# Expert items of 32 rows in four column groups in place of 64 rows in two

### What is the reference?

```python
N_EXPERTS = 32; TOP_K = 4; D_EXPERT = 1024; SWIGLU_LIMIT = 7.0; SWIGLU_ALPHA = 1.702

logits = h2 @ w_router + b_router            # 256 x 32
vals, idx = lax.top_k(logits, TOP_K)         # each token picks 4 of 32 experts
gate = softmax(vals)
def expert_block(xb, e):                     # the rows that picked expert e
    up = xb @ w_up[e] + b_up[e]              # 1024 -> 2048
    glu, lin = split(up, 2)
    glu = minimum(glu, LIMIT); lin = clip(lin, -LIMIT, LIMIT)
    act = glu * sigmoid(ALPHA * glu) * (lin + 1.0)
    return act @ w_down[e] + b_down[e]       # 1024 -> 1024
out[token] += gate * expert_block(...)       # 1024 (token, expert) pairs in all
```

### Which lines change?

An item holds 32 rows. The 128 partitions are cut into four column groups (GROUPS), and each matmul of the projections covers 256 columns (WIDE) in place of 512. The first half of the activation still goes to SBUF; the second is clamped and multiplied in its bank of PSUM. The next item's bias matmuls wait for that item's rows first. The making of the item list is rewritten for more blocks for each expert (8 in place of 4).

```diff
-CAP = 64
+CAP = 32
+GROUPS = 128 // CAP
+WIDE = 1024 // GROUPS
 BLOCKS = S // CAP
 OVER = BLOCKS * E
 ITEMS = E + S * TOPK // CAP
...
-            for b in range(1, BLOCKS):
-                dve.tensor_copy(gx[:, :, E * b:E * b + E], gx[:, :, 0:E])
+            dve.tensor_copy(gx[:, :, E:E * BLOCKS].rearrange("p t (b e) -> p t b e", e=E),
+                            gx[:, :, 0:E].unsqueeze(2).broadcast_to([P, TT, BLOCKS - 1, E]))
...
-            st(ts(lists[0:1, 1, :], items, float(E), -float(E), ALU.is_ge, ALU.mult))
-            for b in range(2, BLOCKS):
-                st(ts(lists[0:1, 2, :], items, float(E * b), -float(E), ALU.is_ge, ALU.mult))
-                st(tt(lists[0:1, 1, :], lists[0:1, 1, :], lists[0:1, 2, :], ALU.add))
-            st(tt(lists[0:1, 3, :], items, lists[0:1, 1, :], ALU.add))
+            ts(table[0:1, 1, :], table[0:1, 0, :], E - 1, None, ALU.bitwise_and)
...
-                    for half in range(2):
-                        ins = mm(bankG[CAP * half:CAP * half + CAP, :], psel[:, t, :], h2[:, t, 512 * half:512 * half + 512],
+                    for g in range(GROUPS):
+                        ins = mm(bankG[CAP * g:CAP * g + CAP, 0:WIDE], psel[:, t, :], h2[:, t, WIDE * g:WIDE * g + WIDE],
                                  start=(t == 0), stop=(t == 1))
...
-                for k in range(4):
-                    for half in range(2):
-                        bank = pb[4 + 2 * half + k // 2]
-                        r = slice(CAP * half, CAP * half + CAP)
-                        ins = mm(bank[:, S * (k % 2):S * (k % 2) + S], ye[r, P * k:P * k + P], pgt[r, :],
+                for k in range(WIDE // P):
+                    for g in range(GROUPS):
+                        r = slice(CAP * g, CAP * g + CAP)
+                        ins = mm(pb[4 + g][:, S * k:S * k + S], ye[r, P * k:P * k + P], pgt[r, :],
                                  start=False, stop=False, skip_group_check=True)
...
                 pe.wait_ge(q["u_free"], i + 1)
+                pe.wait_ge(q["x_rows"], i + 1)
...
                     for b, bank in enumerate((bankU0, bankU1)):
-                        for half in range(2):
-                            a = D * b + 512 * half
-                            ins = mm(bank[CAP * half:CAP * half + CAP, :], xe[:, k, :], ring[:, k, a:a + 512], start=False, stop=(k == CHUNKS - 1))
+                        for g in range(GROUPS):
+                            a = D * b + WIDE * g
+                            ins = mm(bank[CAP * g:CAP * g + CAP, 0:WIDE], xe[:, k, :], ring[:, k, a:a + WIDE], start=False, stop=(k == CHUNKS - 1))
...
-                ts(gl[:], bankU0[:], LIMIT, None, ALU.min)
-                ts(ln[:], bankU1[:], LIMIT, -LIMIT, ALU.min, ALU.max).then_inc(q["u_free"], 1)
+                lin = bankU1[:, 0:WIDE]
+                ts(gl, bankU0[:, 0:WIDE], LIMIT, None, ALU.min).then_inc(q["u_free"], 1)
+                ts(lin, lin, LIMIT, -LIMIT, ALU.min, ALU.max).then_inc(q["clamped"], 1)
                 dve.wait_ge(q["u_free"], i + 2)
-                dve.scalar_tensor_tensor(ln[:], ln[:], 1.0, gl[:], ALU.add, ALU.mult).then_inc(q["steps"], 1)
+                dve.wait_ge(q["clamped"], i + 1)
+                dve.scalar_tensor_tensor(lin, lin, 1.0, gl, ALU.add, ALU.mult).then_inc(q["steps"], 1)
                 dve.wait_ge(q["steps"], i + 1)
                 dve.wait_ge(q["sig_ready"], i + 1)
-                dve.tensor_tensor(act_e[:], ln[:], sg[:], ALU.mult).then_inc(q["act_ready"], 1)
+                dve.tensor_tensor(act_e, lin, sg, ALU.mult).then_inc(q["act_ready"], 1)
                 dve.wait_ge(q["act_turned"], i + 1)
-                dve.tensor_copy(actT[:], bankY[:].rearrange("p (c n) -> p c n", c=4)).then_inc(q["act_t"], 1)
+                dve.tensor_copy(actT[:], bankY[:, 0:WIDE].rearrange("p (c n) -> p c n", n=P)).then_inc(q["act_t"], 1)
```

More of the change, by code:

```diff
@@ L58 @@
 VECTOR_STEPS = 46
-CONST_COLS = dict(ident=128, flip=128, causal=128, before=128, pick=512, iota=2 * CAP, column=OVER, rev=384, fwd=480,
+CONST_COLS = dict(ident=128, flip=128, causal=128, before=128, pick=512, iota=GROUPS * CAP, column=OVER, rev=384, fwd=480,
                   mask=416, mask_tail=META, cos=3 * HD2, sin=3 * ROPE, pair=2, number=1, twice=E)
@@ L97, in constants @@
     put("pick", np.repeat(np.eye(MH, dtype=np.float32), P, axis=1))
-    put("iota", np.tile(np.arange(CAP, dtype=np.float32), (P, 2)))
+    put("iota", np.tile(np.arange(CAP, dtype=np.float32), (P, GROUPS)))
     future = np.where(j > i, NEG, 0.0).astype(np.float32)
@@ L203 @@
 PASS_SEMS = """sel_ready hot_ready pg_ready bias_used u_free sig_ready act_ready gathered x_rows
-scattered x_copied x_turned pg_turned pg_rows act_turned act_t y_rows acc_done steps""".split()
+scattered x_copied x_turned pg_turned pg_rows act_turned act_t y_rows acc_done steps clamped""".split()
 AGAIN = {
@@ L262, in build @@
         ante_free = s["y_squared"]
+        item_begun = s["yg_cols"]
         ante_copied = ctx.enter_context(nc.semaphore("anteroom_copied"))
@@ L379, in build @@
         gtT = b2("gates_t_sb", [E, S])
-        over = b2("over", [P, 6, OVER])
+        over = b2("over", [P, 5, OVER])
         pickc = b2("pick_col", [P, 1])
-        lists = b2("list_rows", [1, 4, ITEMS + 1])
         table = b2("list_table", [1, 3, ITEMS + 1], I32)
         psel = b2("psel", [P, TT, CAP])
-        pg = b2("pg", [P, TT, 2 * CAP])
+        pg = b2("pg", [P, TT, GROUPS * CAP])
         hot = b2("hot", [2 * E, CAP])
-        xrow = b2("x_expert_rows", [P, 512])
+        xrow = b2("x_expert_rows", [P, WIDE])
         xe = b2("x_expert", [P, CHUNKS, CAP])
         work = b2("pass_work", [P, 4, 512])
-        gl, ln, sg, act_e = (work[:, i, :] for i in range(4))
+        gl, sg, act_e = (work[:, i, 0:WIDE] for i in range(3))
         YC = work[:].rearrange("p a n -> p (a n)").rearrange("p (k n) -> p k n", k=CHUNKS)
-        actT = b2("act_t_e", [P, 4, P])
-        ye = b2("y_expert", [P, 512])
+        actT = b2("act_t_e", [P, WIDE // P, P])
+        ye = b2("y_expert", [P, WIDE])
         last_tile = b2("anteroom_last", [P, SLOT])
@@ L494, in expert_columns @@
         def expert_columns(act):
-            turned = pb[0][:].rearrange("p (c h n) -> p c h n", c=4, h=2)
+            turned = pb[0][:, 0:WIDE].rearrange("p (c g n) -> p c g n", c=WIDE // P, g=GROUPS)
             for k in range(CHUNKS):
-                ins = act.activation(xe[:, k, :], turned[:, k % 4, k // 4, :], ACT.Identity, bias=mod[:, 24 + k:25 + k], scale=A2[:, k:k + 1])
+                ins = act.activation(xe[:, k, :], turned[:, k % 2, k // 2, :], ACT.Identity, bias=mod[:, 24 + k:25 + k], scale=A2[:, k:k + 1])
             return ins
@@ L694, in scalar_block1 @@
             act.wait_ge(q1["gathered"], 1)
-            act.activation(xrow[:], pb[3][:], ACT.Copy).then_inc(q1["x_copied"], 1)
+            act.activation(xrow[:], pb[3][:, 0:WIDE], ACT.Copy).then_inc(q1["x_copied"], 1)
             act.wait_ge(q1["x_turned"], 1)
@@ L1005, in vector_block1 @@
             by_expert = over[:, 0, :].rearrange("p (e b) -> p e b", b=BLOCKS)
-            st(dve.tensor_copy(over[:, 5, 0:E], pb[7][:, 2 * E:3 * E]))
+            st(dve.tensor_copy(over[:, 4, 0:E], pb[7][:, 2 * E:3 * E]))
             dve.memset(by_expert[:, :, 0], 1.0)
             for b in range(1, BLOCKS):
-                ins = ts(by_expert[:, :, b], over[:, 5, 0:E], float(CAP * b), None, ALU.is_gt)
+                ins = ts(by_expert[:, :, b], over[:, 4, 0:E], float(CAP * b), None, ALU.is_gt)
             st(ins)
-            st(dve.tensor_tensor_scan(over[:, 1, :], ones[:, 0:OVER], over[:, 0, :], 0.0, ALU.mult, ALU.add))
+            st(dve.tensor_tensor_scan(over[:, 1, :], ones[:, 0:1].broadcast_to([P, OVER]), over[:, 0, :], 0.0, ALU.mult, ALU.add))
             st(stt(over[:, 2, :], over[:, 1, :], C["number"][:, 0:1], over[:, 0, :], ALU.is_equal, ALU.mult))
@@ L1034, in vector_block1 @@
             dve.wait_ge(s["list_turned"], 1)
-            items = lists[0:1, 0, :]
-            st(dve.tensor_copy(items, pb[6][0:1, 256:256 + ITEMS + 1]))
-            st(ts(lists[0:1, 1, :], items, float(E), -float(E), ALU.is_ge, ALU.mult))
-            for b in range(2, BLOCKS):
-                st(ts(lists[0:1, 2, :], items, float(E * b), -float(E), ALU.is_ge, ALU.mult))
-                st(tt(lists[0:1, 1, :], lists[0:1, 1, :], lists[0:1, 2, :], ALU.add))
-            st(tt(lists[0:1, 3, :], items, lists[0:1, 1, :], ALU.add))
             done_by = over[0:1, 1, :].rearrange("p (e b) -> p e b", b=BLOCKS)[:, :, BLOCKS - 1]
-            dve.tensor_copy(table[0:1, 0, :], items)
-            dve.tensor_copy(table[0:1, 1, :], lists[0:1, 3, :])
+            st(dve.tensor_copy(table[0:1, 0, :], pb[6][0:1, 256:256 + ITEMS + 1]))
+            ts(table[0:1, 1, :], table[0:1, 0, :], E - 1, None, ALU.bitwise_and)
             dve.tensor_copy(table[0:1, 2, 0:E], done_by).then_inc(s["table_ready"], 1)
@@ L1519, in turn_rows @@
```

(22 more changed lines are left out.)

### What does the profiler show before the change?

One profiled execution on the slowest core, in us unless ns is written; L12 is line 12 of the kernel. 1 busy time (PEld: TensorE's weight loads), 2 busy tenths in 40 slices (PEclk: granted clock), 3 DMA queues, 4 the chain that ended last, 5 costly groups with the idle time before them and its releaser, 6 DMA issues.

```text
span 2007.7 us, 27189 instructions
## 1 busy us (share of the span) xinstructions
PE 1935.9 (96%) x9937; PEld 1182.1 (59%) x9938; DVE 634.2 (32%) x1337; ACT 403.6 (20%) x975; POOL 730.4 (36%) x401
## 2 busy tenths in 40 slices
PE   7999989999999999999999998999999999999999
PEld 5788743333333333333333334877888888788887
DVE  1573642323323232333232223473101016520100
ACT  1222432222122121221122123252000012510000
POOL 0000027777776777777767773000000000000000
PEclk8989989999999999999999999999999999999999
DMA  9793579999999999999999999432443552344430
GB/s 309 220 306 127 208 300 385 416 418 418 417 419 387 417 419 417 417 419 417 417 398 410 418 419 346 154 127 84 139 123 87 177 185 80 120 152 130 116 101 21
DMA packets 245904, 553.94 MB, mean 276 GB/s; under 512 B 16560, under 2 KB 178722, under 8 KB 212946
## 3 DMA queue, kind: packets, MB, share of 16 engines
q1 hardware_dynamic: 236336, 547.96, 72.5%
q10 hardware_dynamic: 8946, 3.87, 0.8%
q0 software_dynamic: 560, 1.25, 0.3%
HBM read 551.98 MB, written 1.06 MB: 275 GB/s over the span
## 4 chain that ended last, share of the span: by engine, by line
PE 63%; DMA 23%; POOL 6%; DVE 4%; issue 1%; ACT 1%; SPq 0%; POOLq 0%; ACTq 0%; DVEq 0%
PE bank L1825 17%; DMA ring_and_columns<-in_w_up_dram 13%; PE bank L1553 8%; PE bank L2057 8%; POOL ring_and_columns L1491 6%; DMA ring_and_columns<-in_w_down_dram 5%; PE bank L1574 4%; PE bank L1830 4%; PE bank L1152 4%; DMA anteroom_last<-in_w_up_dram 3%; DMA anteroom_last<-in_w_down_dram 3%; PE bank L1840 2%; PE bank L1411 1%; PE bank L1946 1%; PE bank L1158 1%
## 5 line engine op out<-in xcount | busy, mean ns | idle before, releaser
L1491 POOL COPY ring_and_columns<-ring_and_columns 128x2048 f32<-128x2048 f32 x298 | 575.4, 1936 | 267.4 <-PE bank L1553 119.5
L1553 PE MATMUL bank<-ring_and_columns,x_expert 128*64 128x512 f32 x2176 | 480.0, 596 | 7.5 <-POOL ring_and_columns L1491 7.5
L1553 PEld LDWEIGHTS bank<-ring_and_columns,x_expert 128*64 128x64 f32 x2176 | 152.2, 137 | 332.9 <-issue 291.0
L1825 PE MATMUL bank<-ring_and_columns 128*128 128x272 f32 (+1 forms) x1536 | 342.4, 386 | 0.0
L1825 PEld LDWEIGHTS bank<-ring_and_columns 128*128 128x128 f32 x1536 | 291.8, 190 | 49.9
L1574 PE MATMUL bank<-ring_and_columns,act_t_e 128*64 128x512 f32 x1088 | 242.4, 598 | 6.8 <-DVE act_t_e L1674 6.8
L1574 PEld LDWEIGHTS bank<-ring_and_columns,act_t_e 128*64 128x64 f32 x1088 | 77.8, 137 | 149.5 <-issue 142.5
L2057 PE MATMUL bank<-ffn_act,ring_and_columns 128*128 128x272 f32 (+1 forms) x704 | 158.1, 386 | 0.0
L1491 POOL COPY ring_and_columns<-anteroom_last 128x2048 f32<-128x2048 f32 x74 | 143.6, 1941 | 38.2 <-DMA anteroom_last<-in_w_up_dram 19.6
L2057 PEld LDWEIGHTS bank<-ffn_act,ring_and_columns 128*128 128x128 f32 x704 | 133.7, 190 | 22.8
L1666 DVE TENSOR_SCALAR pass_work<-bank 128x512 f32<-128x512 f32 x34 | 23.5, 691 | 374.3 <-PE bank L1553 374.3
(11 more groups left out here) (504 smaller groups left out, 1820.2 us busy)
## 6 DMA issues: line engine op xcount, KB each, us to landing
ring_and_columns<-in_w_up_dram SPq DMA_DIRECT2D x207, 1024.0 KB, 10.1
ring_and_columns<-in_w_down_dram SPq DMA_DIRECT2D x103, 1024.0 KB, 10.3
anteroom_last<-in_w_up_dram SPq DMA_DIRECT2D x49, 1024.0 KB, 10.1
ring_and_columns<-in_w_gu_dram SPq DMA_DIRECT2D x44, 1024.0 KB, 5.6
ring_and_columns<-in_w_in_dram SPq DMA_DIRECT2D x33, 1024.0 KB, 10.7
anteroom_last<-in_w_down_dram SPq DMA_DIRECT2D x25, 1024.0 KB, 10.3
ring_and_columns<-in_w_ada_dram SPq DMA_DIRECT2D x24, 1024.0 KB, 10.9
ring_and_columns<-in_w_down_dram SPq DMA_DIRECT2D x32, 704.0 KB, 5.9
```

The source lines that it names most:

```text
L1491: pool.tensor_copy(ring[:, j, :], waiting_tile(g)).then_inc(ante_copied, 1)
L1553: ins = mm(bank[CAP * half:CAP * half + CAP, :], xe[:, k, :], ring[:, k, a:a + 512], start=False, stop=(k == CHUNKS - 1))
L1825: ins = mm(bank[:, 0:columns], w[:, k, P * m:P * m + P], src[:, k, 0:columns], start=(k == 0), stop=(k == CHUNKS - 1))
```

### How fast was the old version?

| | us |
|---|---|
| runs | 2007.71, 2017.32, 2011.70 |
| median | 2011.7 |
| profiled execution: its time, its span | 2007.71, 2007.7 |
| TensorE matmul busy | 1935.9 (96%) |
| GpSimd busy (the copies of slabs) | 730.4 (36%) |
| VectorE, ScalarE busy | 634.2, 403.6 |
| last copy of an expert's slab ends | 1223.6 |
| last down projection ends, last scatter ends | 1237.6, 1240.3 |
| first up projection starts | 279.1 |

### Faster or slower?

The edit cost 1.3% of the run time.

| | before | after |
|---|---|---|
| median | 2012.1 us | 2040.3 us |
| profiled execution: its time, its span | 2007.71, 2007.7 us | 2042.87, 2041.1 us |
| items | 34 | 47 |
| first copy of a slab starts | 282.9 us | 300.7 us |
| last copy of an expert's slab ends | 1223.6 us | 1255.9 us |

The changed kernel is slower: ratio 1.0131, 95% interval 1.0105 to 1.0158. TensorE has less to do and the kernel takes longer. The median before is now that of four runs. The profiled execution is the fastest of the four before (2007.71 to 2017.32 us) and the slowest of the four after (2035.12 to 2042.87 us), so the two traces lie 33 us apart (by their spans) and the medians 28 us.

What follows compares the result with a forecast made beforehand. The expert stage was taken to be bound by the DMA's weight stream. Gains of 7 (stream stalls), 2 (first expert) and 4 us (tail) sum to 13 us, from 2011.7 to about 1999 us, range 1983 to 2025 us.

Steps and rivals of the forecast that it cites:

- The cost of TensorE's part: Expert stage, TensorE: four column groups run together, an item takes 15 to 16 us, perhaps 50 items, 775 us against 940.
- Its named way to a slower kernel: Expert stage: groups overlap incompletely, 84 ns per matmul, item 20.5 us, 85 us more, 2097 us; given little, slower overall 0.20.
- The bound: Expert stage: left to the DMA, which saves no bytes; one expert's 12.58 MB of weights takes 30.1 us at 418 GB/s.
- the gain is ... what the stream loses now: Expert stage, weight stream: stalls at the two experts with a second item, some 7 us in all, are gained.
- A few microseconds at the first expert, whose slabs come free sooner: Start of the expert stage: the first expert's slabs come free sooner, a gain of 2 us in the sum.
- The tail: End of the expert stage: 14 us lag vanishes if the last expert has one item, stays with two; 4 us gain counted.
- The lower clock: Expert stage: TensorE, waiting between slabs, is granted its lower clock; keeps up with single items, not pairs; no size given.

### Why was the prediction wrong?

The prediction gave 1999 us, faster, with 1983 to 2025 us as its range; 2040.3 us were measured, against 2012.1 us before. In the expert stage, DMA streams the weights in slabs of 1 MB into an anteroom of five tiles, and GpSimd copies each slab from there into its place in a ring, once the place is free.

**The cost of TensorE's part was right.** It said that four column groups run together and an item falls to 15 to 16 us, with about 50 items. The changed kernel has 47 items of 14.3 us, with the up projection at 7.04 and the down projection at 3.66 us. Its named way to a slower kernel, groups that don't overlap, did not happen. It gave this little weight with a wrong reason: it put the 84 ns for each matmul, of the one place where the kernel before has this shape, down to waits for weights. They were the clock: 60 ns at a granted clock of 1.00 and 103 to 114 ns at about 0.5, and at full clock the changed kernel shows 57 ns. Its price for that way, 85 us, was also set against a sum (34 items of 27.65 us, 940 us) and not against the stage as it ran, 959 us from the first up projection to the last down projection, which leaves 66 us.

**The bound was right too.** It said that the stage would be left to the DMA, at 30 us for an expert. Between 650 and 1050 us the stream ran at 419 GB/s with TensorE busy for 297 of 400 us.

**The step that failed: "the gain is ... what the stream loses now".** It took the stalls of the weight stream, 7 us before, as something that faster items do away with, and compared 47 to 50 short items with the DMA's time as sums over the stage. But a place of the ring is given free only by the last item of its expert, and when the copies stop the stream has only some 8.6 us in hand, and needs some 3.6 us to flow again once they go on. What counts is the time from the last copy of an expert's slab to the first place that its last item frees. For an expert with two items of 64 rows that is the rest of the first item, 7.9 us. For one with three of 32 rows it is the rest of the first and the whole second, 17.7 us, though each item takes half the time. The two experts that had two items now have three, and the stream loses 28 us there where it lost 7. With third items left out these two holes in the stream closed (421 to 423 GB/s) and the kernel fell by 24 us, from a ratio to the kernel before of 1.0131 to 1.0013.

**"A few microseconds at the first expert, whose slabs come free sooner" had the wrong sign.** The first expert has 48 rows: one item before, two now. Its slabs come free only from the second, the first copy starts at 300.7 in place of 282.9 us, and the stream moves 24.1 in place of 28.7 MB in the first 80 us, 11 us lost. With this one item taken out the kernel fell by 19 us. An empty second item for the first expert in the kernel before, with nothing else changed, cost 34 us, of which 26 are there at the end of the expert stage; in the execution that was profiled 5 more come from a dip of the clock in the next block.

**The tail.** The prediction counted 4 us of gain, as a lag of 14 us that vanishes if the last expert has one item and stays if it has two. It has 45 rows, so two, and the lag stays: the last down projection ends 16 us behind the last copy of a slab (14 before). With one item there, the kernel fell by 13 us.

**The lower clock** was named as a smaller risk. It came, 0.84 between 650 and 1050 us in place of 1.00, and cost nothing in the expert stage that these runs show: with one item for each expert the clock was lower still, 0.76 to 0.80, and the kernel took 1982.7 us, 1.45% less than the kernel before, though it also had 15 items less to work off.

**The main cause, then:** the changed kernel is 28 us slower (33 us between the spans of the two profiled executions) because smaller items make more experts, the first and the two largest among them, hold their places in the ring through an item that frees none, and the DMA, which sets the pace, stands still meanwhile: 11 us at the first expert and 21 us in the two holes more than before, 32 us of the 32.3 by which the last copy of a slab came later in the traces. Taking the second and third items away took all of it back and 1.45% more; three of these 15 items, the first expert's second and the two third ones, made all of the 52 us that this took off the time from the first up projection to the last copy. The half of the change that keeps the activation in PSUM gains 5 us by itself (2009.7 us, ratio 0.9976, interval 0.9953 to 0.9998).

What the prediction could have done from the same material: the list gives an item for each 32 rows begun, so any expert between 33 and 64 rows, the first one too, would have two. The length of the list was estimated; where in the order of experts the extra items fall was not asked.

### What carries over to other kernels?

Where a stream of weights sets the pace and a buffer is freed only by the last of several users, the sum of the users' times doesn't tell the cost: look at the longest time in which nothing is freed, and compare it with how far the stream can run ahead (17.7 us against 8.6 us here), less what it needs to start again (some 3.6 us). Cutting the work on one set of weights into smaller items can lengthen that time even when each item gets faster, and it is worst at the first, where the stream has nothing in hand, and at the last, where nothing runs beside it. A faster engine that isn't the bottleneck pays only by what it shortens there.

### What did the runs show of the hardware?

Column groups scale: one up projection takes 13.91 us as 64 matmuls of 512 columns in two groups, and 7.04 us as 128 of 256 columns in four, 217 and 55 ns for each, so a quarter of the time for half the columns. The Trainium skill, TensorEngine Tiling (Array Packing), Performance Considerations, gives 4x column tiling for a left side of 32 columns and 2x for 64; the trace agrees, with a factor of 1.98 between the two.

A multiply-add on VectorE over 512 columns took 1970 ns with both inputs in SBUF, while GpSimd was copying for some three quarters of the time, and 700 ns with one input in PSUM and its result there; before the change it was the one step of the activation far from the 690 ns of its neighbours. The Trainium skill, SBUF — State Buffer, Who interferes with whom, says that an instruction of VectorE with two inputs in SBUF contends with one of GpSimd that reads SBUF, and that one with at most one input there, outside the two-port modes, does not. The two traces agree. In the kernel before:

```profile
384.09 1.89 POOL L1491 COPY ring_and_columns<-ring_and_columns 128x2048 f32<-128x2048 f32 x1 [0.55 <-DMA ring_and_columns<-in_w_up_dram]
384.54 1.98 DVE L1669 SCALAR_TENSOR_TENSOR pass_work<-pass_work 128x512 f32<-128x512 f32 x1
386.55 0.69 DVE L1672 TENSOR_TENSOR pass_work<-pass_work 128x512 f32<-128x512 f32 x1
386.57 4.38 POOL L1491 COPY ring_and_columns<-ring_and_columns 128x2048 f32<-128x2048 f32 x2 [0.59 <-DMA ring_and_columns<-in_w_up_dram]
```

The multiply-add starts within a copy and ends 0.54 us after it, in 1.98 us. The multiply behind it also has two inputs in SBUF and takes its 0.69 us, but it starts 0.02 us ahead of the next two copies, and these take 4.38 us where two take 3.73 us elsewhere: the one that starts second waits. With one input in PSUM the multiply-add also starts within a copy and takes 0.70 us:

```profile
380.68 1.89 POOL L1491 COPY ring_and_columns<-anteroom_last 128x2048 f32<-128x2048 f32 x1 [0.60 <-PE bank L1553]
382.07 0.70 DVE L1670 SCALAR_TENSOR_TENSOR bank<-bank,pass_work 128x512 f32<-128x512 f32 x1
```

The granted clock went between its two levels, 1.2 and 2.4 GHz, within one expert's up projection (1.94 and 1.07 us for 16 matmuls of the same shape, some 5 us apart) while TensorE waited 0.5 to 1.4 us between slabs, and was full (1.00) in every 5 us stretch of the first hole in the stream, where TensorE was busy for 4.84 to 5.00 of 5 us. With the same matmuls and 9.4 of 10 us busy just ahead, it was 0.76 and 0.73 as the means of two stretches of 10 us in the next block in one execution (one item more for the first expert, in the kernel before) and stayed at 1.00 in another (the kernel before), which cost 4.8 us.
